# The first modulation of a decoder block, loaded and summed in two halves of its columns

## The edit

Each of the eight pieces of ada_w is loaded and summed in two halves of 1024 columns: first all eight pieces of columns 0 to 1023 (shift1), then those of columns 1024 to 2047 (scale1). The column matmuls are split alike; those of the first half run before the first tile's transposes. W_k is issued by GpSimd after the ninth of the 16 sums, W_v after the fourteenth, and x tiles 0, 1 and 2 behind transfers 8, 14 and 15 of ada_w (counted from 0), tile 3 behind all. VectorE scales tile 0 after sum 14, and tiles 1 and 2 after the last sum. The second halves have semaphores of their own, which the merge stage later takes over for its x loads.

```diff
         def sync_proj(e):
             e.dma_start(out=cT, in_=cT_d).then_inc(cT_in, 16)
-            for kt in range(8):
-                e.dma_start(out=adaw[kt], in_=adaw_v[kt, :, 0:2048]).then_inc(adaw_in[kt], 16)
-                if kt == 1:
+            for i in range(16):
+                half, kt = i // 8, i % 8
+                e.dma_start(out=adaw[kt][:, half * 1024:(half + 1) * 1024], in_=adaw_v[kt, :, half * 1024:(half + 1) * 1024]).then_inc((adaw2_in if half else adaw_in)[kt], 16)
+                if i == 2:
...
-                if kt >= 4:
-                    sync_x(e, kt - 4)
-            for pos in range(4, 7):
+                if i in (8, 14, 15):
+                    sync_x(e, (8, 14, 15).index(i))
+            for pos in range(3, 7):
                 sync_x(e, pos)
...
-        def tensor_mod(e):
-            e.wait_ge(mod0_s, 8)
-            for ct in range(16):
+        def tensor_mod(e, half):
+            e.wait_ge(mod0_s, 8 * half + 8)
+            for ct in range(8 * half, 8 * half + 8):
                 mm = e.matmul(bank(5, 1, off=ct), lhsT=aacc0[:, ct * 128:(ct + 1) * 128], rhs=onesm[:, 0:1], start=True, stop=True)
             mm.then_inc(modmm_s, 1)
...
             e.wait_ge(ident_s, 1)
+            tensor_mod(e, 0)
             tensor_tr_h(e, 0)
-            tensor_mod(e)
+            tensor_mod(e, 1)
...
-            for kt in range(8):
-                e.wait_ge(adaw_in[kt], 16)
+            for i in range(16):
+                half, kt = i // 8, i % 8
+                ac, aw = aacc0[:, half * 1024:(half + 1) * 1024], adaw[kt][:, half * 1024:(half + 1) * 1024]
+                e.wait_ge((adaw2_in if half else adaw_in)[kt], 16)
                 if kt == 0:
-                    e.tensor_scalar(out=aacc0, in0=adaw[0], scalar1=cact[:, 0:1], scalar2=None, op0=ALU.mult).then_inc(mod0_s, 1)
+                    e.tensor_scalar(out=ac, in0=aw, scalar1=cact[:, 0:1], scalar2=None, op0=ALU.mult).then_inc(mod0_s, 1)
                 else:
-                    e.wait_ge(mod0_s, kt)
-                    e.scalar_tensor_tensor(out=aacc0, in0=adaw[kt], scalar=cact[:, kt:kt + 1], in1=aacc0, op0=ALU.mult, op1=ALU.add).then_inc(mod0_s, 1)
-                if kt >= 6:
-                    vector_xscale(e, kt - 6)
+                    e.wait_ge(mod0_s, i)
+                    e.scalar_tensor_tensor(out=ac, in0=aw, scalar=cact[:, kt:kt + 1], in1=ac, op0=ALU.mult, op1=ALU.add).then_inc(mod0_s, 1)
+                if i == 14:
+                    vector_xscale(e, 0)
+            vector_xscale(e, 1)
             vector_xscale(e, 2)
-            e.wait_ge(modmm_s, 1)
+            e.wait_ge(modmm_s, 2)
...
         def gpsimd_mod(e):
-            for i in range(2):
-                e.dma_start(out=Wkv[:, :, i * 512:(i + 1) * 512], in_=win_v[:, :, 512 + i * 512:1024 + i * 512]).then_inc(Wkv_in[i], 16)
...
-            for pos in range(4):
+            e.wait_ge(mod0_s, 9)
+            e.dma_start(out=Wkv[:, :, 0:512], in_=win_v[:, :, 512:1024]).then_inc(Wkv_in[0], 16)
+            gpsimd_xrs(e, 0)
+            e.wait_ge(mod0_s, 14)
+            e.dma_start(out=Wkv[:, :, 512:1024], in_=win_v[:, :, 1024:1536]).then_inc(Wkv_in[1], 16)
+            for pos in range(1, 4):
                 gpsimd_xrs(e, pos)
-            e.wait_ge(mod0_s, 8)
+            e.wait_ge(mod0_s, 16)
```

More of the change, by code:

```diff
@@ L313, in build_nc @@
         adaw_in = [sem("adaw_in_then_x1_out%d" % i) for i in range(8)]
+        adaw2_in = [sem("adaw2_in_then_xT_in%d" % i) for i in range(8)]
         Wkv_in = [sem("Wkv_in%d" % i) for i in range(2)]
@@ L1228, in build_nc @@
         sgc_in = [sem("sgc_in%d" % i) for i in range(3)]
-        xT_in = [sem("xT_in%d" % i) for i in range(8)]
+        xT_in = adaw2_in
         xTh_in = sem("xTh_in")
@@ L1501, in vector_merge @@
                     if x % 2 == 0:
-                        e.wait_ge(*((xTh_in, 16) if ci == 4 else (xT_in[4 * (ci % 2) + x // 2], 16 * (ci // 2 + 1))))
+                        e.wait_ge(*((xTh_in, 16) if ci == 4 else (xT_in[4 * (ci % 2) + x // 2], 16 * (ci // 2 + 2))))
                     e.scalar_tensor_tensor(out=xs_, in0=bank(o_bank("out", ci, x), n), scalar=mod2c[:, x:x + 1], in1=xs_, op0=ALU.mult, op1=ALU.add).then_inc(x1_s, 1)
```

## The computation

```python
c_act = jax.nn.silu(c)
mod = c_act @ ada_w[l] + ada_b[l]          # ada_w: 1024 x 6144
shift1, scale1, gate1, shift2, scale2, gate2 = [m[:, None, :] for m in jnp.split(mod, 6, axis=-1)]
h = rms_norm(x, norm1_g[l]) * (1 + scale1) + shift1
z = h @ w_in[l]                            # q | k | v | p | g_attn | g_pool
```

## The kernel as it stood

| | |
|---|---|
| time, median of 3 runs | 1849.73 us (1849.47 to 1971.01) |
| time of the profiled execution | 1853.12 us |
| its span, slowest core | 1851.6 us (cores 1834.9 to 1851.6) |
| PE busy | 1655.4 us, 89% |
| DVE busy | 960.8 us, 52% |
| ACT busy | 1024.4 us, 55% |
| POOL busy | 602.5 us, 33% |
| HBM read and written | 168.59 and 44.14 MB |

### Its profile

The page is one execution under the profiler, slowest core; times in us unless marked ns, Lnnn a source line. Parts: engine busy times, 40 slices in busy tenths (PEclk is TensorE's granted clock), DMA queues, the critical chain, the costliest instruction groups (busy, mean ns, idle before and its releaser), DMA issues.

```text
span 1851.6 us, 38049 instructions; the slowest of 8 cores (1834.9 to 1851.6 us)
## 1 busy us (share of the span) xinstructions
PE 1655.4 (89%) x13888; PEld 1178.2 (64%) x13982; DVE 960.8 (52%) x1770; ACT 1024.4 (55%) x1157; POOL 602.5 (33%) x545
## 2 busy tenths in 40 slices
PE   0689889889886799999999999988879999999999
PEld 0445545545554588778777887754447888886444
DVE  3565545545553444544454444234667888886111
ACT  0345445445443498989999899842345555553000
POOL 0344334334333203518448000023223444442000
PEclk9999889999898799999999999999999999999999
DMA  9983444443534503215134022634573544452342
GB/s 248 181 180 105 120 115 121 124 104 106 135 103 94 155 2 115 63 43 143 47 98 120 2 54 56 129 104 116 155 150 41 63 59 52 55 66 61 111 114 91
DMA packets 163757, 185.21 MB, mean 100 GB/s; under 512 B 64180, under 2 KB 126132, under 8 KB 160824
## 3 DMA queue, kind: packets, MB, share of 16 engines
q1 hardware_dynamic: 104088, 152.75, 29.4%
q0 software_dynamic: 59488, 30.02, 13.3%
HBM read 168.59 MB, written 44.14 MB: 115 GB/s over the span
## 4 chain that ended last, share of the span: by engine, by line
PE 61%; DVE 14%; POOL 7%; issue 7%; DMA 6%; ACT 4%; SPq 1%; DVEq 0%; POOLq 0%; ACTq 0%
PE psum L1610 16%; PE psum L944 13%; PE psum L980 12%; PE psum L1645 8%; POOL arena L726 6%; DVE arena L647 6%; DMA SGS<-arena 3%; PE psum L1345 2%; DVE arena L655 2%; ACT arena L1053 2%; DMA arena<-ada_w 2%; DVE arena L633 2%; PE psum L1386 2%; PE psum L431 2%; PE psum L1388 1%
## 5 line engine op out<-in xcount | busy, mean ns | idle before, releaser
L1053 ACT ACTIVATE arena<-psum 128x1536 bf16<-128x1536 f32 (+1 forms) x392 | 528.2, 1434 | 52.2 <-PE psum L944 20.4
L944 PE MATMUL psum<-arena 96*128 96x256 bf16 (+1 forms) x2304 | 313.7, 272 | 11.8 <-ACT arena L1053 9.4
L1610 PE MATMUL psum<-arena 128*128 128x258 bf16 x2816 | 313.9, 274 | 8.3 <-ACT arena L1407 5.2
L980 PE MATMUL psum<-arena 128*128 128x256 bf16 (+1 forms) x2304 | 314.9, 272 | 4.0 <-issue 2.7
L441 PE MATMUL psum<-arena 128*128 128x512 bf16 x1250 | 297.3, 386 | 18.8 <-DVE arena L647 8.6
L1610 PEld LDWEIGHTS psum<-arena 128*128 128x128 bf16 x2816 | 275.9, 98 | 45.6 <-issue 8.6
L944 PEld LDWEIGHTS psum<-arena 96*128 96x128 bf16 x2304 | 203.3, 97 | 85.5 <-issue 52.3
L980 PEld LDWEIGHTS psum<-arena 128*128 128x128 bf16 x2304 | 221.1, 98 | 34.3 <-issue 6.3
L441 PEld LDWEIGHTS psum<-arena 128*128 128x128 bf16 x1312 | 126.2, 99 | 165.4 <-issue 37.4
L1656 ACT ACTIVATE arena<-psum,arena 128x512 f32<-128x512 f32 x176 | 136.3, 776 | 142.3 <-PE psum L1610 142.2
L1103 DVE RECIPROCAL arena<-psum 64x256 f32<-64x256 f32 (+1 forms) x72 | 114.4, 1588 | 86.3 <-PE psum L980 85.5
(11 more groups left out here) (138 smaller groups left out, 1676.0 us busy)
## 6 DMA issues: line engine op xcount, KB each, us to landing
arena<-xw SPq DMA_DIRECT2D x64, 512.0 KB, 4.3
arena<-ada_w SPq DMA_DIRECT2D x32, 512.0 KB, 3.9
arena<-wup POOLq DMA_DIRECT2D x44, 256.0 KB, 5.2
arena<-ada_w SPq DMA_DIRECT2D x8, 1024.0 KB, 24.3
arena<-w_in POOLq DMA_DIRECT2D x8, 1024.0 KB, 44.5
VS<-arena SPq DMA_DIRECT2D x16, 512.0 KB, 5.5
KS<-arena SPq DMA_DIRECT2D x16, 512.0 KB, 5.3
SGS<-arena SPq DMA_DIRECT2D x8, 1024.0 KB, 9.8
```

Source lines behind the costliest of these rows:

```text
L944: mm = e.matmul(bank(3 * sp + i, nq, off=o), lhsT=Kaug[hb_][0:96, kt * 128:(kt + 1) * 128], rhs=Qaug[hb_][0:96, s * 256 + q0:s * 256 + q0 ...
L980: mm = e.matmul(bank(out_bank(slot), nq, off=q0), lhsT=Vaug[hb_][:, 2 * n + ktl, :], rhs=pf[:, 512 * i + o:512 * i + o + nq], start=first ...
L1053: e.activation(out=pf[:, lo:n], in_=psum[:, sp * 1536 + lo:sp * 1536 + n], func=AF.Exp).then_inc(ex_s, 1)
L1610: mm = e.matmul(bank(step_pair[j] * 2 + i, 258), lhsT=W[:, k, which * 128:(which + 1) * 128], rhs=h2T[:, k, 2 * st_ + i, :], start=k == 0, ...
```

## Expected

DMA transfers were taken to bound the first 64 us. The last piece gives 8 us and the tail 2, so 10 us, less 1 to 2 for late W_v and shared queues: 1841 us, 80% range 1836 to 1849.

## Measured

About level: a run takes 0.25% less time than it did.

The changed kernel took 1846.52 us (median of 20 runs), the kernel before 1850.45 us beside it. The ratio is 0.9975, with a 95% interval of 0.9964 to 0.9985: 4.6 us faster (0.0025 x 1850), between 2.8 and 6.7 us. In the experiments further down, pairs of cores often ran at a lower granted clock, which widens the intervals; there a "mean time" is that of the runs in which every core's mean granted clock was above 0.965, and I compare, above all, the starts in the traces, as means of all eight cores.

What follows compares the result with a forecast made beforehand.

Steps and rivals of the forecast that it cites:

- The last piece of ada_w: Start, before the first projection matmul: the last piece lands at 42 to 44 us, some 8 us sooner.
- The tail behind it: From the last sum's start, 51.37 to 61.07 us: 9.7 us shrinks to some 7 to 8, held by x tile 2.
- First K: First tile's K projection, ending the start: 10 us gained, 8 from the last piece and 2 from the tail.
- The step that failed: After the 10 us gain: 1 to 2 us off for late W_v and x tiles sharing queues with W_q and W_gate.
- The split: Behind the last piece: last sum halves, 2.35 to about 1.2 us; 32 column matmuls halve, 6.96 to 3.5 us.
- My strongest way to the other side: First tiles wait for late W_v and x tiles, the start is given back: 1853 us; no separate chance given.

## Looking back

### Why the prediction was half right

I predicted 1841 us, 8.7 us under the 1849.73 of before; the kernel took 1846.52, 4.6 us less by the ratio of 0.9975. The direction and the range held; the gain was a little over half of the forecast.

- **The last piece of ada_w, forecast 8 us sooner, at 42 to 44 us.** It came at 42.0 us instead of 51.5 (mean of the cores). Right, and by the cause given: W_v (landed at 60.2 us) and the rest of W_k (48.8) come behind it. Loading in this order alone, with whole pieces, one sum for each and one set of matmuls, brought it in at 34.2 us.
- **The tail behind it, forecast to shrink by 2 us** because x tile 2 would hold VectorE up. It shrank from 9.7 to 5.4 us on the slowest core. x tile 2 was scaled at 47.64 us, and the columns followed at 48.31; it cost less than I feared. First K: 12.8 us sooner on that core, 13.5 on the mean, where I had 10. These 3.5 us more hid part of the next error; that the time still fell into the range is partly luck.
- **The step that failed: "1 to 2" us off for W_v issued late and for x tiles sharing the queues.** This term is 5.8 to 7.5 us. The lead of 13.5 us at the first K is 6.0 at the second (means of the cores); the profile of the slowest core names one wait in between, 8.05 us of TensorE for W_v, which landed at 60.2 us instead of 50.4 on the mean. With V of the first three tiles projected from W_k, all transfers unchanged, the lead at the second K was 13.5 us, at the 19th tile, when the start is over, still 12.8 where the changed kernel has 7.0, and the mean time of five runs 12.5 us under the kernel before (the ratio, 0.9966 with 0.9923 to 1.0009, is too wide to show it by itself). So the wait for W_v is the main cause that the change brought 4.6 us and not some 12. Why the time fell by less than the 7.0 us of lead at the 19th tile is not resolved.
- **Why W_v was late.** I saw that it would be issued late, but gave no working for the 1 to 2 us. By its own 2.1 MB alone, at the 0.29 MB per us that I had worked out, W_v would by estimate follow the last piece by 7 us and be there before the first K. But it goes behind W_k in one queue, and x tiles 3 to 6, which TensorE needs only later, go beside it in the other. With these four held back W_v landed at 52.2 us. That run was still no better (its mean time 4.2 us under before), because tile 3's late landing then held ScalarE's and GpSimd's queues and with them the first tile's normalisation: the wait had moved.
- **The split I counted as a gain; it gave none that lasts.** Alone it shortened the tail to 5.2 us and delayed the last piece by 4.9 us (56.4 for 51.5): 1.0025 of before, interval 0.9985 to 1.0064. The order of the loads alone gave a lead of 8.1 us once the start is over, the whole change 7.0. In both the second K came 4.2 us behind W_v's landing, so a shorter tail ahead of the first K could not last. I did not see that halves of rows are smaller packets: beside W_k the two queues moved equal numbers of packets (592 and 581), and so ada_w got fewer bytes. A lower rate of half rows by themselves is not shown (330 GB/s from 15 to 25 us, whole rows 331, means of the cores). Why the pieces come 4 us later when loaded in two passes over the rows than when both halves of a row follow each other (56.4 and 52.2 us) stays open; in the two passes the DMA engines of core 6 were only 0.22 busy from 50 to 60 us while the last piece was still under way, so it was not the sum of the bytes.
- **My strongest way to the other side**, that W_v comes so late that all is given back, named the right mechanism; it ate about half.

### What to carry to other kernels

Where transfers bound the start, list for each transfer who needs it first, and follow the chain one step past the event that you speed up: here the first K came 13.5 us sooner, and the next operand in line, held back to make room, took back about half of it. A transfer that is moved back should not be overtaken by those needed later still, and an engine that works in order should not have one of these ahead of work that is due. Moving a load pays only up to the next landing.

### What the runs showed of the hardware

- Two busy queues shared the DMA engines by packets, not by bytes: 385 to 386, 592 to 581, 563 to 558 in stretches of 10 us. In other stretches the counts part (830 for the weights to 414 from 40 to 50 us in the changed kernel); I take one queue to have run short of work there, which is not shown. With rows of ada_w halved to 4 KB in the kernel before, W_v on the other queue landed 10.1 us sooner (40.3 for 50.4) without a change to it.
- A weight load that GpSimd issued began to move late: W_k's issue on core 6 started at 24.77 us, and its queue had moved 15 packets by 30 us, and 581 in the 10 us after. The Trainium skill, "DMA: Bandwidth & Descriptors", "Specifications", gives about 1 us to the first byte on that path; here the first packet began at 29.2 us by the trace's packet records, 4.4 us after the start of the issue (5.4 us in the kernel before, 1.56 to 6.97 us), and the measurement decides.
